# Stick-breaking steps of over 512 keys: GpSimd multiplies the upper keys' weights while VectorE scans the lower 512

## The edit

In steps of over 512 keys of the stick-breaking heads (`split`), GpSimd waits for the scans of the upper part and for that part's S, multiplies the upper keys' weights of both heads and signals a new semaphore `upper_ready`. VectorE's multiply after the lower scans covers the lower 512 keys only. TensorE waits for `upper_ready` in addition before it turns a step, and VectorE waits for it before the first scan of the next step, which overwrites SC. `n_upper[n]` counts the split steps among the first n. The upper part has 128, 256, 384 and 512 keys at t = 4 to 7. Scans and all other instructions stay as they are.

```diff
@@ stage_items
+                upper_ready = sem("upper_ready")
...
+                split = lambda n: not fox(n) and len(parts(n)) > 1
+                n_upper = [sum(1 for i in range(n) if split(i)) for n in range(NS + 1)]
@@ the block of GpSimd, behind the masks
+                    for n in range(N_SB):
+                        if split(n):
+                            w, s, first = keys(n), S[n % (AHEAD + 1)], SEQ - keys(n)
+                            pool.wait_ge(scanned, 2 * n_parts[n] + 2)
+                            pool.wait_ge(s_ready, n_parts[n] + 1)
+                            pool.tensor_tensor(s[:, :, 512:w], s[:, :, 512:w], SC[:, :, first + 513:SEQ + 1], ALU.mult).then_inc(upper_ready, 1)
@@ TensorE, turn(n)
                             pe.wait_ge(sb_ready, n + 1)
+                            if n_upper[n + 1]:
+                                pe.wait_ge(upper_ready, n_upper[n + 1])
@@ VectorE, stick(n)
                             if not top:
                                 dve.wait_ge(scanned, 2 * x)
+                            if c == 0 and n_upper[n]:
+                                dve.wait_ge(upper_ready, n_upper[n])
...
                         dve.wait_ge(scanned, 2 * n_parts[n + 1])
                         dve.wait_ge(s_ready, n_parts[n + 1])
-                        dve.tensor_tensor(s[:, :, 0:w], s[:, :, 0:w], SC[:, :, first + 1:SEQ + 1], ALU.mult).then_inc(sb_ready, 1)
+                        w = min(w, 512)
+                        dve.tensor_tensor(s[:, :, 0:w], s[:, :, 0:w], SC[:, :, first + 1:first + 1 + w], ALU.mult).then_inc(sb_ready, 1)
```

## What the kernel has to compute

```python
z = einsum('bhqd,bhkd->bhqk', q, k) * HEAD_DIM ** -0.5
mask = k_pos[None, :] < q_pos[:, None]
log_skip = where(mask, log_sigmoid(-z), 0.0)
later = cumsum(log_skip, axis=3, reverse=True) - log_skip
w = where(mask, exp(log_sigmoid(z) + later), 0.0)
out = einsum('bhqk,bhkd->bhqd', w, v)
```

## Where the time went without the edit

| | |
|---|---|
| Time before, median of 3 runs | 1579.94 us (1576.72 to 1584.7) |
| The profiled execution | 1581.84 us, its span 1580.1 us |
| TensorE busy | 1454.2 us, 92% |
| VectorE busy | 845.6 us, 54% |
| ScalarE busy | 694.8 us, 44% |
| GpSimd busy | 170.1 us, 11% |
| Stick-breaking steps | from 593 to about 750 us of the span |

### One profiled run, no edit

The page is one execution under the profiler, slowest core; times in us unless marked ns, Lnnn a source line. Parts: engine busy times, 40 slices in busy tenths (PEclk is TensorE's granted clock), DMA queues, the critical chain, the costliest instruction groups (busy, mean ns, idle before and its releaser), DMA issues. The chain is left out here.

```text
span 1580.1 us, 23315 instructions
## 1 busy us (share of the span) xinstructions
PE 1454.2 (92%) x9031; PEld 1206.1 (76%) x9031; DVE 845.6 (54%) x1049; ACT 694.8 (44%) x939; POOL 170.1 (11%) x126
## 2 busy tenths in 40 slices
PE   6999999999999998888888899899978998999985
PEld 4799899999999995555666699778736876878862
DVE  6421011113324209999656545532266998999966
ACT  7421011113223217777666611211116766777743
POOL 0000000000000001000000012111102333343320
PEclk9999999999999998999999999999978999999997
DMA  9373433337565516334441044543357898999566
GB/s 339 91 185 118 109 110 105 111 104 210 189 191 172 176 69 195 100 117 122 150 133 32 9 159 137 184 155 120 123 187 234 259 339 277 273 277 288 124 160 243
DMA packets 234456, 263.85 MB, mean 167 GB/s; under 512 B 92989, under 2 KB 186277, under 8 KB 234338
## 3 DMA queue, kind: packets, MB, share of 16 engines
q1 hardware_dynamic: 224842, 227.75, 45.6%
q0 software_dynamic: 9504, 34.61, 9.1%
HBM read 241.61 MB, written 74.18 MB: 200 GB/s over the span
## 5 line engine op out<-in xcount | busy, mean ns | idle before, releaser
L739 PE MATMUL G<-hhi,proj_whi 128*128 128x384 f32 x768 | 177.9, 339 | 0.0
L739 PE MATMUL G<-hhi,proj_wlo 128*128 128x384 f32 x768 | 175.5, 336 | 0.0
L739 PE MATMUL G<-hlo,proj_whi 128*128 128x384 f32 x768 | 175.4, 336 | 0.0
L815 DVE TENSOR_TENSOR proj_wlo<-proj_wraw,proj_whi 128x1024 fp32r<-128x1024 f32 x32 | 39.1, 1222 | 233.5 <-ACT proj_whi L761 233.5
L2164 DVE TENSOR_TENSOR experts_ulo<-plain,experts_uhi 128x2048 fp32r<-128x2048 f32 (+1 forms) x68 | 151.1, 2225 | 16.2 <-ACT experts_uhi L2098 13.8
L739 PEld LDWEIGHTS G<-hhi,proj_whi 128*128 128x128 f32 x768 | 135.7, 188 | 2.4 <-DVE proj_wlo L815 1.9
L739 PEld LDWEIGHTS G<-hlo,proj_whi 128*128 128x128 f32 x768 | 137.4, 188 | 0.0
L739 PEld LDWEIGHTS G<-hhi,proj_wlo 128*128 128x128 f32 x768 | 137.4, 188 | 0.0
L2098 ACT ACTIVATE experts_uhi<-plain 128x2048 fp32r (+1 forms) x68 | 126.5, 1865 | 16.5 <-DMA plain<-in_w_dram 9.6
L1161 ACT ACTIVATE items_WT<-TB 128x512 f32<-128x512 f32 (+1 forms) x168 | 86.5, 555 | 75.3 <-PE TB L1092 74.5
L2026 PE MATMUL G<-experts_uhi,experts_ghi 128*128 128x512 f32 x264 | 109.5, 415 | 8.8 <-DVE experts_glo L2169 7.0
(11 more groups left out here) (339 smaller groups left out, 2683.4 us busy)
## 6 DMA issues: line engine op xcount, KB each, us to landing
plain<-in_w_dram SPq DMA_DIRECT2D x132, 512.0 KB
plain<-in_w_dram SPq DMA_DIRECT2D x33, 1024.0 KB
proj_wraw<-in_w_ada_dram SPq DMA_DIRECT2D x24, 512.0 KB
proj_wraw<-in_w_in_dram SPq DMA_DIRECT2D x20, 512.0 KB
gate_d<-proj_full SPq DMA_DIRECT2D x15, 576.0 KB, 2.8
pre_raw<-in_w_ada_dram SPq DMA_DIRECT2D x32, 256.0 KB, 6.5
out_dram<-proj_tok SPq DMA_DIRECT2D x32, 256.0 KB, 4.5
proj_wraw<-in_w_gate_dram SPq DMA_DIRECT2D x16, 512.0 KB
```

Of the source, the lines that this page charges most:

```text
L739: m = pe.matmul(G[:, g + c, 0:CH], w[r][:, k, :], a[:, k, c * CH:(c + 1) * CH], start=k == 0 and q == 0, stop=k == KD - 1 and q == 2)
L815: dve.tensor_tensor(lo, src, hi.bitcast(F32), ALU.subtract).then_inc(w_lo, 1)
```

## Measured

The edit hardly moved the run time (+0.4%).

The changed kernel takes 1587.78 us against 1580.91 in runs side by side (medians of nine each), a ratio of 1.004 with a 95% interval of 1.0027 to 1.0054: slower by 6.9 us. The direction came as forecast and is clear of the noise, but 6.9 us is a little under the 7.9 that were called distinguishable: by the prediction's own chances it fell on the less likely side of that bound (0.36 for within, 0.61 for slower).

A forecast was written before the change was run, and what follows sets the result against it. VectorE's run to the turn of t = 7, then ScalarE and TensorE, bounds each pair. Per pair 6.25 - 1.20 - 2.66 = +2.39; four pairs less 1.29 slack give 8.3, taken as +9.5: 1589.5 us, range 1579 to 1596.5.

The forecast's parts named there:

- The exclusion: Wide steps: VectorE's two-SBUF-input scans and multiplies cannot run beside GpSimd's multiply; net +2.39 us per pair.
- not slower at 1578: Rival for the wide steps: scans do not exclude GpSimd, its time hides; -2 us, chance 0.16.
- all of the saving at 1569.3: Rival: GpSimd hidden and all of VectorE's saved multiply time counts, 10.6 us less; chance 0.03.
- the first rival: Scans run beside GpSimd unblocked; only saving ahead of t = 6's lower scan counts, at most 3.2 us; chance 0.16.
- GpSimd's time: Upper multiplies of t = 4 to 7, on a line through later stages' rows: 6.25 us per pair, 25.0 in all.
- The give-back: Wide steps: start-up already done when a waiting instruction proceeds returns 0.30 us per change of hands, 1.20 per pair.
- The order: Wide steps: VectorE's first lower scan starts, GpSimd stands behind it, then the second head's scan stands for the whole multiply.
- The slack: Gap between the multiply and TensorE's turn of t = 7 absorbs 1.29 us over the four pairs.
- the second loop: Chain through the lower scan of t = 6, which ScalarE awaits before R of t = 7; about +2.2 us per pair.
- nothing given back: Case where changes of hands in the wide steps return no time: +13.1 us instead of +8.3.
- GpSimd last: Rival: VectorE's queued instructions always win, GpSimd runs behind the lower multiply, turns and next steps wait; +16.3 us, chance 0.09.
- The new waits: Added semaphore waits of VectorE and TensorE in the stick-breaking steps: some 0.02 us each, below half a microsecond in all.

The follow-up runs named there:

- e2: Kernel before plus GpSimd multiplies of the change's sizes on a tile of its own, nobody waiting for them; 1.0096 of the kernel before.
- e11: Kernel before plus GpSimd memsets on a tile of its own after the upper scans, nothing read, nobody waiting; 1.0009 of the kernel before.
- e8: Changed kernel with GpSimd copying the upper scan into its own tile instead of multiplying, upper keys left unmultiplied; 1.0049 of the kernel before.
- e1: Changed kernel with GpSimd's multiply replaced by a memset of its own tile, waits kept, upper keys unmultiplied; 1587.94 us, 1.0035 of the kernel before.
- e4: Changed kernel with GpSimd waiting for the lower multiply, so it never runs beside a scan; 1.0068 of the kernel before.
- e10: Changed kernel with TensorE's value products of t = 7 moved behind the next pair's scores of t = 2; 1.0039 of the kernel before.

## Looking back

### Why the prediction was right, and where its sum was off

**The exclusion** was the step that decided, and it held for the scan, of which the trace of before had no row beside GpSimd: e2 against e11, and e8 with its copy, show that a read by GpSimd is what stops it. The Trainium skill, "SBUF — State Buffer", section "Who interferes with whom", says also that a GpSimd instruction which only writes does not contend; e1 and e11 agree, with scans of 1.25 us beside memsets. The two rivals without it, not slower at 1578 and all of the saving at 1569.3, fall by the rows of t = 7. e1's stage, 3.5 us below before, is what the first rival would have brought. That it agrees with the rival's "at most 3.2" is partly luck: that sum had 0.80 in each of four pairs, e1 has nothing in the first two, 0.8 in the third and 2.7 in the last.

**GpSimd's time** was the term most off: the line through 18 and 1024 columns gave 6.25 us a pair, measured were 5.28. The row of 2.388 us at 1024 columns did not carry over to these tiles; the same shape takes 2.00 here and 1.89 in e2. That is 3.9 us over four pairs. Why the later stage's rows are longer stays open.

**The give-back** of 0.30 at each change of hands came out as 0.24: at t = 7 the four scans grew from 4.91 to 6.67 or 6.68 for 2.00 of GpSimd, at t = 6 from 4.37 to 5.68 for 1.55. The order was wrong: GpSimd was not held behind the first lower scan but came in at 708.24, level with it, and the first scan stood, not the second, at t = 5 to 7 of every pair. The order that was forecast appeared once, in the first wide step of e2. The sum doesn't depend on it.

**The slack** of 1.29 us gave only 0.31, in the second pair (0.73 before, 0.42 after); in the first and third it grew from 0.32 to 0.42. Chains of ScalarE and TensorE after, from their timelines:

```profile
704.62 1.02 ACT L1151 ACTIVATE items_stick_rows<-G 128x1024 f32<-128x1024 f32 x1 [1.75 <-DVE items_stick_rows L1219]
```

```profile
706.18 0.66 PE L1104 MATMUL TB<-all_ident,items_S 128*128 128x128 f32 x4 [1.70 <-ACT items_WT L1173]
...
714.17 1.09 PE L1104 MATMUL TB<-all_ident,items_S 128*128 128x128 f32 x8
```

The multiply of t = 7 ended at 713.75, the turn began 0.42 us later, not 0.10: it followed the second loop. ScalarE waited 1.75 us for the lower scan of t = 6 (0.63 before), and from that scan's end, 704.52, to the scan of t = 2 it is 17.23 us, as before (715.14 - 697.90 = 17.24). The whole growth lies ahead of it: 704.52 - 680.60 = 23.92 against 21.91. The prediction had this loop at +2.2; it is +2.0. With the measured sizes its sum would have been 1.09 + 1.55 + 0.64 - 3 x 0.24 - 0.27 - 0.53 = 1.76, and the other 0.25 is TensorE's clock, as follows.

**TensorE's clock** was not in the sum. After, in the windows:

```profile
684.30:687.70 3.40, 3.40 (x16) 1.65 (x12) 3.37 (x5) 1.43 (x5) 0.00 (x0) 0.50 1.26 285
```

It was at half in this stretch, and the scores made in it took 2.38 us; the same scores of the kernel before took 1.35. The rows of after, then of before:

```profile
685.61 2.38 PE L1069 MATMUL G<-first_q 64*128 64x128 f32 x8
```

```profile
680.45 1.35 PE L1059 MATMUL G<-first_q 64*128 64x128 f32 x8
```

So R of t = 4 came late, VectorE waited 0.74 us until 689.10, and GpSimd's multiply lay in that gap:

```profile
688.43 0.64 POOL L986 TENSOR_TENSOR items_S<-items_S,items_stick_rows 128x256 f32<-128x256 f32 x1 [19.34 <-DVE items_stick_rows L1219]
```

From the first to the last scan of t = 4 it is 691.56 - 687.62 = 3.94 us against 3.29 before, +0.65, where the exclusion alone takes 0.64 - 0.24 = 0.40. Over the pair, with t = 5 at 4.70 against 3.84: 0.65 + 0.86 + 1.31 - 0.80 = 2.0.

**The total**: from the scan of t = 2 to the end of the multiply of t = 7 VectorE takes 1.66, 1.72, 1.91 and 1.90 us longer in the four pairs, where 5.28 - 4 x 0.24 - 2.66 = 1.66 is the exclusion's part; the stage loses 7.0. So the mechanism was right, and that 9.5 and 6.9 lie so near owes something to errors that met: GpSimd's time was put 3.9 us too high and 1.2 us were added to the sum by judgement, while the give-back was put 1.0 too high, the slack 1.0 too high, and the clock was left out. The forecast of 9.5 lay above both the measured and its own lower sum of 8.3; leaning away from the sum that the rows carried, towards "nothing given back", was the wrong way. *GpSimd last*, priced at +16.3, was built as e4 and gave +10.8. The new waits are within the bound of half a microsecond as far as e1 shows: its period reaches 38.35 with all of them in place.

### What to carry to other kernels

Before a share of VectorE's work goes to GpSimd to run beside the rest, look at where both read: if VectorE's instruction takes two inputs from SBUF and GpSimd's reads SBUF, their times add, and GpSimd's is the longer one (2.00 us against the 1.07 saved). GpSimd's side of this condition was varied here (e1, e2, e8, e11); VectorE's side rests on the earlier trace rows, as no run gave the scan another kind of input. Find out first which chain sets the period: here moving one group of TensorE's products took away the 1.67 us that VectorE stood ahead of t = 2, other waits took up most of it (the period fell by 0.7), and it still gave 0.3%, 4.6 us; the hand-over to GpSimd, had it been unhindered, would have given some 3.5 (e1's stage), and not the 10.6 that VectorE's rows add up to. Where a sum has a term from a row of another stage, keep that row's doubt in the range and not in the forecast.

### What the runs showed of the hardware

A GpSimd memset beside scans costs them nothing (1251 ns), a copy of 1.05 us stretches one by 0.8, a multiply of 2.00 us by 1.8. The stopped scan's row starts at its usual place, so the stall shows as length (3.06 us) and not as idle time, and VectorE's busy time rises (850.8 against 845.6 us) while it does less. Stretches of 3.4 us at half TensorE clock fell at other places in each kernel and moved single periods by 0.6 us (the second of the kernel before, 39.78 against 39.16 for the third) to 1.5 (e10). A difference of periods is only safe where both have none inside or where it is known what the stretch cost: of the 2.0 us of the change's third period 0.25 are such a cost.
